# Carrying products of four 32-token chunks: issued chunk by chunk, or product by product

### Which function is being tuned?

```python
def _wkv_step(S, inp):
    r, w, k, v, kk, kka = inp
    sa = jnp.einsum('bhij,bhj->bhi', S, -kk)
    S = S * w[:, :, None, :] + sa[..., None] * kka[:, :, None, :] + v[..., None] * k[:, :, None, :]
    y = jnp.einsum('bhij,bhj->bhi', S, r)
    return S, y
...
    S, y = lax.scan(_wkv_step, S0.astype(f32), seq)
```

### What does the change do?

For each tile, the loop over the four chunks is put inside, once for each of the three products: first product 1 of chunks 0 to 3, then product 2 of chunks 0 to 3, then product 3 of chunks 0 to 3.

```diff
             for x in range(2):
-                for c in range(4):
-                    rows = slice(32 * c, 32 * c + 32)
-                    at = 256 * x
+                at = 256 * x
+                chunks = [slice(32 * c, 32 * c + 32) for c in range(4)]
+                for c, rows in enumerate(chunks):
                     nc.tensor.matmul(PS[:, c, at:at + P], AW[rows, x, 0, :, :], TK[rows, x, 0, :], start=True, stop=True)
+                for c, rows in enumerate(chunks):
                     nc.tensor.matmul(PS[:, c, at + P:at + 2 * P], TK[rows, x, 0, :], AW[rows, x, 1, :, :],
                                      start=True, stop=False)
+                for c, rows in enumerate(chunks):
                     mm = nc.tensor.matmul(PS[:, c, at + P:at + 2 * P], TK[rows, x, 1, :], TK[rows, x, 2, :],
                                           start=False, stop=True)
                 if step == 2 and x == 0:
                     pe_turn(pe, i, 2)
             mm.then_inc(gk_done, 1)
```

### Where does the old version spend its time?

How to read it: one execution, slowest core, us unless ns; L and a number is a source line. 1 busy time by engine, 2 the same in 40 slices (tenths; PEclk the granted TensorE clock), 3 DMA queues, 4 the chain that set the end, 5 groups by cost and what they waited for, 6 DMA issues and landing times. The chain is left out here.

```text
span 4444.1 us, 72112 instructions
## 1 busy us (share of the span) xinstructions
PE 4041.6 (91%) x29289; PEld 3836.3 (86%) x29289; DVE 3034.1 (68%) x3965; ACT 1459.4 (33%) x2056; POOL 1473.1 (33%) x778
## 2 busy tenths in 40 slices
PE   5897899999899866989999999999997999999997
PEld 4897787888788755979999999999997999999996
DVE  1565453554455353246998888888877999999996
ACT  1343321221222111124233444444424444444333
POOL 0332322222232220002356444444433444444441
PEclk7998888988888876999999999999998999999998
DMA  8221222222222213212247999999998999999994
GB/s 365 82 88 51 79 76 77 95 76 73 88 85 65 77 65 143 86 57 99 82 145 255 379 384 374 380 386 386 385 358 328 373 377 387 373 378 380 377 356 172
DMA packets 214274, 982.33 MB, mean 221 GB/s; under 512 B 21953, under 2 KB 101953, under 8 KB 106561
## 3 DMA queue, kind: packets, MB, share of 16 engines
q1 hardware_dynamic: 92256, 524.19, 31.2%
q0 software_dynamic: 57984, 409.37, 23.4%
q10 hardware_dynamic: 63840, 46.15, 3.2%
HBM read 917.54 MB, written 62.09 MB: 220 GB/s over the span
## 5 line engine op out<-in xcount | busy, mean ns | idle before, releaser
L93 PE MATMUL PS<-first_HH,tail_WH 128*128 128x352 f32 (+1 forms) x3072 | 974.0, 317 | 59.6 <-DVE first_HL L1744 32.0
L95 PE MATMUL PS<-first_HH,tail_WL 128*128 128x352 f32 (+1 forms) x3072 | 958.4, 312 | 0.0
L94 PE MATMUL PS<-first_HL,tail_WH 128*128 128x352 f32 (+1 forms) x3072 | 956.3, 311 | 0.0
L93 PE MATMUL PS<-dn_BH,tail_WH 128*128 128x352 f32 x2048 | 669.1, 327 | 38.2 <-DVE dn_BL L2324 25.0
L95 PE MATMUL PS<-dn_BH,tail_WL 128*128 128x352 f32 x2048 | 660.2, 322 | 0.0
L94 PE MATMUL PS<-dn_BL,tail_WH 128*128 128x352 f32 x2048 | 658.6, 322 | 0.0
L93 PEld LDWEIGHTS PS<-first_HH,tail_WH 128*128 128x128 f32 x3072 | 582.3, 190 | 64.1 <-issue 32.0
L2300 POOL DMA_INDIRECT dn_VR<-in_v_rows,tail_EI x192 | 435.1, 2266 | 574.9 <-DVEq L2343 553.8
L2049 POOL DMA_INDIRECT up_UR<-in_u_rows,tail_EI x192 | 423.1, 2204 | 501.0 <-DVEq L2130 481.1
L94 PEld LDWEIGHTS PS<-first_HL,tail_WH 128*128 128x128 f32 x3072 | 583.3, 190 | 0.5
L95 PEld LDWEIGHTS PS<-first_HH,tail_WL 128*128 128x128 f32 x3072 | 581.9, 189 | 0.0
(11 more groups left out here) (401 smaller groups left out, 7854.4 us busy)
## 6 DMA issues: line engine op xcount, KB each, us to landing
tail_WR<-in_peer_u SPq DMA_DIRECT2D x128, 1024.0 KB, 9.0
tail_WR<-in_peer_v SPq DMA_DIRECT2D x128, 1024.0 KB, 8.1
mix_RING<-in_w_ada SPq DMA_DIRECT2D x88, 1024.0 KB, 4.9
mix_RING<-in_w_in SPq DMA_DIRECT2D x37, 1024.0 KB, 4.9
tmp_z<-up_ZB ACTq DMA_DIRECT2D x128, 176.0 KB, 7.7
tmp_gd<-up_STG ACTq DMA_DIRECT2D x22, 1024.0 KB, 18.4
dn_GG<-tmp_gd SPq DMA_DIRECT2D x16, 1408.0 KB, 10.1
dn_ZI<-tmp_z SPq DMA_DIRECT2D x128, 176.0 KB, 6.1
```

The costliest lines, as they stand in the source:

```text
L93: nc.tensor.matmul(out, r32(wh), r32(xh), start=first, stop=False)
L94: nc.tensor.matmul(out, r32(wh), r32(xl), start=False, stop=False)
L95: return nc.tensor.matmul(out, r32(wl), r32(xh), start=False, stop=last)
```

### How long did it take before?

| what | value |
|---|---|
| time, median of 3 executions | 4436.85 us (4435.96 to 4437.73) |
| span of the profiled execution | 4444.1 us |
| TensorE matmul (PE) busy | 4041.6 us (91%) |
| TensorE weight load (PEld) busy | 3836.3 us (86%) |
| VectorE (DVE) busy | 3034.1 us (68%) |
| carrying products, first and last start | 529.8 and 1698.4 us |

### What was predicted before the run?

The prediction took the TensorE-VectorE hand-offs of the head-pair phase as the bound. Half of 24 x 3.6 us is 43; less 5 for filling and emptying and a tenth for other waits, 34 remain: 4403 us, range 4386 to 4438.

### Did it help?

Run time went down by 1.4%.

| | before | after |
|---|---|---|
| time, median of 4 executions | 4436.41 us (4428.51 to 4437.73) | 4372.33 us (4363.16 to 4381.06) |
| ratio, 95% interval | | 0.9864 (0.9844 to 0.9884) |
| span of the profiled execution | 4444.1 us | 4368.1 us |
| first to last carrying product | 1169.0 us | 1091.8 us |
| sum of the 24 stretches of carrying products | 105.6 us | 44.9 us |

The kernel became 1.4% faster, about 60 us by the ratio and 76 us between the two profiled executions. The forecast was 34 us. The profiled execution of before is longer than all four of its times above, so what follows, read from the two profiles, shows some 12 to 16 us more than the times do. All of the difference between the profiles lies in the head-pair phase: outside the carrying products' range the changed kernel is 1.2 us longer.

What follows compares the result with a forecast made beforehand.

Steps and rivals of the forecast that it cites:

- The step that VectorE waits for the last product: Head-pair phase: VectorE idles for the last carrying product after each of 24 steps, 68.1 us; time saved reaches the end nearly whole.
- a tenth, some 4 us, for other waits: Head-pair phase: a tenth of the gain left after the strips' filling and emptying is taken back by other waits.
- The step from two strips to four: Carrying-product stretch: neighbours on different 32-row strips run four at once, not about two; about 1.6 us in place of 3.2.
- The rival, that loading 128 columns of weights allows only two at once: Carrying products: two strips at once is a weight-loading limit, not the order's; time stays at 4437 us; same, chance 0.22.
- The 5 us taken off for filling and emptying the strips: Carrying-product stretches: 5 us subtracted from the 43 us gain for filling and emptying the strips.
- The mean stretch of 3.6 us: Head-pair phase: estimated mean of the 24 stretches, as some steps run at the lower clock (mean product 305 ns against 270).
- The clock: Head-pair phase: a less busy TensorE is granted the low clock for more of it, some 15 us: 4452; slower, chance 0.07.

### Why the forecast missed

**The cause.** A stretch is the 24 carrying products of one step; each of the eight head pairs has three steps, the third for the samples. Neighbouring products of a stretch now stand on different 32-row strips of the array, and four run at once in place of two: a pass, one of the two records of a float32 product, starts every 28 ns against 55. With the same order but all four chunks on one strip, passes came every 111 ns and the kernel took 4545.9 us. At the full clock the overlap is worth 16 x 1.63 us in the first two steps and about 8 x 1.95 us in the third (4.32 us chunk by chunk, 2.37 by product), 41.7 us. The other 35.5 of the 77.2 us by which the phase shrank between the two profiled executions came with a higher granted clock, a mean of 0.88 in the phase against 0.85: 19 us in the third stretches, five of which had run wholly at 1.2 GHz, and 16.5 between the stretches, where TensorE's busy time fell by 20 us for the same matmuls.

**The step that VectorE waits for the last product, so that the time goes to the end nearly whole: right.** The wait fell from 68.1 to 21.0 us. With only the third step reordered, the stretches shrank by 32.8 us and the phase by 35.2. The forecast took off a tenth, some 4 us, for other waits; TensorE's idle time in the phase did grow by 3.7 us.

**The step from two strips to four: right.** For the step shown, about 1.6 us in place of 3.18 was expected from the first product to the next transposes, and it took 1.55. The forecast had read four at once off the modulation matmuls, at 26 ns a pass; these go round four column strips, with weights of 32 columns, so that row strips would do the same was an analogy, and it held. The rival, that loading 128 columns of weights allows only two at once, falls with it. The 5 us taken off for filling and emptying the strips were too many: the stretches of the first two steps halved (3.25 to 1.62 us), and the third's fell short of half by 0.21 us each, 1.7 us in all.

**The mean stretch of 3.6 us: too small, it was 4.4 (105.6 / 24).** It was scaled from the mean duration of a record, 305 ns against 270. The third step has two small matmuls between its tiles and takes 4.32 us at the full clock, which adds 0.36 to the mean; no term stood for that. And the low spells add 0.80, where the scaling gave 0.41: in a spell a record takes 417 ns, 1.54 times 270, but the third stretch 7.73 us, 1.79 times 4.32. By itself this does not explain the miss: with 4.4 in the same sum the forecast would have been a gain of 43 us in place of 34, against 60 measured by the ratio.

**The clock: the wrong sign, and the step that failed.** The sum let the clock give back nothing beyond what halving the stretches takes out of their low spells. Otherwise it named the clock as a risk only, that a less busy TensorE is granted the low clock for more of the phase, some 15 us. TensorE was granted it for less, 256 us of the phase against 349, and with that came the 35.5 us above.

Why the clock rose is shown in part. With the first two steps reordered alone (4396.7 us) most third stretches came off their low spell though their order was untouched, but the 5.3 us behind them still ran at 0.69 to 0.70 of full speed, in all six pairs that a projection follows. With the third step reordered as well, and everything just ahead of it alike, these ran at 1.00 in all six. With all products issued twice by product, in stretches somewhat shorter than the old ones at the full clock (2.96 against 3.25 us, 3.71 against 4.32), no product ran at the low clock and the kernel took 4402.3 us, not the 4425 to 4440 expected if the length of the stretches alone decided. So third stretches by product, which have more products in less time, went with the full clock behind them. It is no strict rule: with the first tile's twelve products issued twice chunk by chunk in the first two steps, one third stretch in the old order, and what followed it, ran at 1.00 too. And the spell moves with timing: with products added chunk by chunk, and no denser work, most third stretches came off it, and the phase grew by less than the added work, 9.2 of 10.7 us and 10.4 of 21.1.

What decides where a spell begins is not settled, and the 35.5 us should be read as the share of these two executions, not as a constant: 23 executions of the kernel before spread from 4410 to 4454 us, and by the ratio, 60 us in all, the clock's part would be about 19 us.

### What carries over to other kernels?

Matmuls with few contraction rows should be issued so that neighbours stand on different row strips; how many run at once is read from the starts of the records, not from their durations. A mean duration hides the clock, so the granted clock of each kind of stretch, the unusual step included, belongs in the sum. Changing a few TensorE stretches moved the clock of the whole phase here, from 0.85 to 0.88 with the shorter ones and to 0.81 with all chunks on one strip, so a range should leave room on both sides.

### What did the runs show of the hardware?

Products on different strips start out of the order in which the kernel has them. In the timeline of the kernel before (start us, us, engine, line, operation, count), chunk 1's first product starts ahead of chunk 0's third, which stands before it in the program:

```profile
530.11 0.37 PE L1059 MATMUL PS<-rw_TKB,rw_SUMS 32*128 32x128 f32 x1
...
530.33 0.27 PE L1062 MATMUL PS<-rw_TKB 32*128 32x128 f32 x1
```

The Trainium skill's page "TensorE: Matmul & The Clock Gate", Part 3, The mechanism, has matmuls start and end strictly in program order; these records differ, and the measurement decides. Its next section, Measured speedup vs the span model, gives 3.07 times for four row strips at 512 columns; here, at 128 float32 columns, 111 ns a pass on one strip against 28 on four is 4.0 times.

The clock behind a stretch can depend on how the same products are ordered in it. Two kernels with the first two steps by product are alike in the 14.3 us up to the third stretch of the third pair, down to busy time and clock (0.71); behind that stretch the clock is 0.70 where it goes chunk by chunk and 1.00 where it goes by product.
